# Start of a transformer trunk kernel: order of the first loads and splits changed

### Which function is being tuned?

```python
h = rms_norm(x, attn_norm)
proj = h @ w_in                      # q|k|v, z, a, b, xb, yb, two gates
qkv, z, a, b, xb, yb, gate_gdn, gate_lru = jnp.split(proj, offsets, axis=-1)
o_gdn = gated_deltanet_branch(qkv, z, a, b, ...)      # conv, chunked delta rule
o_lru = rglru_branch(xb, yb, ...)                     # conv, gates, linear scan
merged = sigmoid(gate_gdn) * (o_gdn @ w_branch_gdn) + sigmoid(gate_lru) * (o_lru @ w_branch_lru)
x = x + merged @ w_out
h = rms_norm(x, mlp_norm)
x = x + square(relu(h @ w_up)) @ w_down
return rms_norm(x, final_norm)
```

### What was edited?

A half of piece 0 (the half of k0) is loaded ahead of x, by itself, and ScalarE and VectorE split it by itself; TensorE waits for that half alone before its first product. The loads of x come in parts of 1, 1, 2, 4, 4 and 4 blocks, with the second half of piece 0 and pieces 1 to 5 between them; the other small loads, w_ab among them, come after piece 5. ScalarE rounds four blocks of x in a row, then splits the next piece, then makes the four squares; VectorE makes four remainders, then the weight remainder, then adds four squares. ScalarE begins with a copy of one column that nobody reads.

```diff
-FIRST_SPLITS = {0: 0, 2: 1, 6: 2, 10: 3, 13: 4, 15: 5}
-X_PARTS = (0, 2, 4, 8, 12, 16)
+FIRST_SPLITS = range(2 + KT // WIDE_K)
+X_PARTS = (0, 1, 2, 4, 8, 12, 16)
@@ SyncE
             sp.dma_start(par[:, :], par_in).then_inc(par_loaded, 16)
+            sp.dma_start(raw(0)[:, 0:HALF], w_stream[0, :, 0, 0:HALF]).then_inc(w_first_loaded, 16)
             for t in range(len(X_PARTS) - 1):
                 ksl = slice(X_PARTS[t], X_PARTS[t + 1])
                 sp.dma_start(x_raw[:, ksl, :], x_t[:, ksl, :]).then_inc(x_loaded[t], 16)
-                if t < 2:
-                    load(t)
+                if t == 2:
+                    sp.dma_start(raw(0)[:, HALF:PIECE], w_stream[0, :, 0, HALF:PIECE]).then_inc(w_loaded[0], 16)
+                if 2 <= t <= 4:
+                    load(t - 1)
+                if t == 4:
+                    load(4)
+            load(5)
+            sp.dma_start(w_ab[:, :], w_ab_in).then_inc(w_ab_loaded, 16)
             sp.dma_start(conv_par[:, :], conv_par_in).then_inc(conv_par_loaded, 16)
-            sp.dma_start(w_ab[:, :], w_ab_in).then_inc(w_ab_loaded, 16)
             sp.dma_start(token_mask[:, :], token_mask_in).then_inc(mask_loaded, 16)
-            for n in range(2, RAW):
+            for n in range(len(FIRST_SPLITS), RAW):
                 load(n)
@@ TensorE
-                    elif part == 0:
+                    elif n == 0 and part == 0:
+                        pe.wait_ge(w_first_split, 1)
+                    elif part == (2 if n == 0 else 0):
                         pe.wait_ge(w_split, SPLIT_INDEX[n] + 1)
@@ ScalarE
             act.wait_ge(eps_ready, 1)
+            run(r_bcol[:, :], eps[:, :], ACT.Copy)
+            act.wait_ge(w_first_loaded, 16)
+            run(w_hi[:, 0, 0:HALF], raw(0)[:, 0:HALF], ACT.Copy).then_inc(w_first_hi, 1)
             act.wait_ge(par_loaded, 16)
-            for k in range(KT):
-                if k in X_PARTS:
-                    act.wait_ge(x_loaded[X_PARTS.index(k)], 16)
-
-                run(act_hi[:, k, :], x_raw[:, k, :], ACT.Copy, scale=par[:, R_ATTN + k:R_ATTN + k + 1])\
-                    .then_inc(act_hi_ready, 1)
-                if k >= 2:
-                    act.wait_ge(sq0_used, k - 1)
-                run(sq0[:, k % 2, :], x_raw[:, k, :], ACT.Square).then_inc(sq0_ready, 1)
-                if k in FIRST_SPLITS:
-                    split(FIRST_SPLITS[k])
+            for k0 in range(0, KT, WIDE_K):
+                for k in range(k0, k0 + WIDE_K):
+                    if k in X_PARTS:
+                        act.wait_ge(x_loaded[X_PARTS.index(k)], 16)
+
+                    run(act_hi[:, k, :], x_raw[:, k, :], ACT.Copy, scale=par[:, R_ATTN + k:R_ATTN + k + 1])\
+                        .then_inc(act_hi_ready, 1)
+                if k0 == 0:
+                    landed_wait(act, 0)
+                    run(w_hi[:, 0, HALF:PIECE], raw(0)[:, HALF:PIECE], ACT.Copy).then_inc(w_hi_ready, 1)
+                split(1 + k0 // WIDE_K)
+                for k in range(k0, k0 + WIDE_K):
+                    if k >= 2:
+                        act.wait_ge(sq0_used, k - 1)
+                    run(sq0[:, k % 2, :], x_raw[:, k, :], ACT.Square).then_inc(sq0_ready, 1)
+            split(1 + KT // WIDE_K)
@@ VectorE
-            for k in range(KT):
-                dve.wait_ge(act_hi_ready, k + 1)
...
-                if k in FIRST_SPLITS:
-                    split(FIRST_SPLITS[k])
+            dve.wait_ge(w_first_hi, 1)
+            tt(w_lo[:, 0, 0:HALF], raw(0)[:, 0:HALF], w_hi[:, 0, 0:HALF].bitcast(F32), ALU.subtract).then_inc(w_first_split, 1)
+            dve.wait_ge(par_loaded, 16)
+            for k0 in range(0, KT, WIDE_K):
+                for k in range(k0, k0 + WIDE_K):
+                    dve.wait_ge(act_hi_ready, k + 1)
+                    stt(out=act_lo[:, k, :], in0=x_raw[:, k, :], scalar=par[:, R_ATTN + k:R_ATTN + k + 1],
+                        in1=act_hi[:, k, :].bitcast(F32), op0=ALU.mult, op1=ALU.subtract).then_inc(act_ready, 1)
+                if k0 == 0:
+                    dve.wait_ge(w_hi_ready, 1)
+                    tt(w_lo[:, 0, HALF:PIECE], raw(0)[:, HALF:PIECE], w_hi[:, 0, HALF:PIECE].bitcast(F32), ALU.subtract)\
+                        .then_inc(w_split, 1)
+                split(1 + k0 // WIDE_K)
+                for k in range(k0, k0 + WIDE_K):
+                    dve.wait_ge(sq0_ready, k + 1)
+                    if k == 0:
+                        nc.vector.tensor_copy(sq_sum[:, :], sq0[:, 0, :]).then_inc(sq0_used, 1)
+                    else:
+                        dve.wait_ge(sq0_used, k)
+                        tt(sq_sum[:, :], sq_sum[:, :], sq0[:, k % 2, :], ALU.add).then_inc(sq0_used, 1)
+            split(1 + KT // WIDE_K)
```

More of the change, by code:

```diff
@@ L465, in build_program @@
         group_loaded = [sem(f"group_loaded{s}") for s in range(GROUPS_LAND)]
-        w_hi_ready = sem("w_hi_ready")
+        w_hi_ready, w_first_loaded, w_first_hi, w_first_split = (sem("w_hi_ready"), sem("w_first_loaded"), sem("w_first_hi"),
+                                                                    sem("w_first_split"))
         w_split = sem("w_split")
```

### Where does the old version spend its time?

The page is one execution under the profiler, slowest core; times in us unless marked ns, Lnnn a source line. Parts: engine busy times, 40 slices in busy tenths (PEclk is TensorE's granted clock), DMA queues, the critical chain, the costliest instruction groups (busy, mean ns, idle before and its releaser), DMA issues.

```text
span 1049.1 us, 13983 instructions; the slowest of 8 cores (1042.6 to 1049.1 us)
## 1 busy us (share of the span) xinstructions
PE 880.9 (84%) x5802; PEld 480.1 (46%) x5802; DVE 389.2 (37%) x686; ACT 254.0 (24%) x378; POOL 17.1 (2%) x48
## 2 busy tenths in 40 slices
PE   4998999999999999999999998666666666666676
PEld 3677877766565566666764433121111111111122
DVE  4678665656465767766655201000000000000001
ACT  4556223332131154433433201111111100000000
POOL 2000100000000000000000000000000000000000
PEclk9999999999999999999999999999999999999999
DMA  9663467768887767868999999999999999999995
GB/s 274 161 211 101 113 136 184 202 155 240 184 230 160 184 188 216 212 168 225 264 328 338 334 291 340 338 337 336 341 343 323 341 341 335 337 338 341 343 338 202
DMA packets 69359, 272.15 MB, mean 259 GB/s; under 512 B 8592, under 2 KB 27024, under 8 KB 47536
## 3 DMA queue, kind: packets, MB, share of 16 engines
q1 hardware_dynamic: 67952, 266.99, 83.9%
q0 software_dynamic: 1344, 4.26, 1.0%
HBM read 266.45 MB, written 4.78 MB: 259 GB/s over the span
## 4 chain that ended last, share of the span: by engine, by line
PE 49%; DMA 41%; DVE 6%; issue 1%; ACT 1%; SPq 1%; DVEq 0%; ACTq 0%
PE ps L820 23%; DMA w_more<-w_stream_in 19%; DMA w_raw<-w_stream_in 15%; PE ps L849 13%; PE ps L856 5%; DMA w_late<-w_stream_in 4%; PE ps L861 4%; DMA w_early<-w_stream_in 3%; DVE y_t L1317 1%; PE ps L1016 1%; PE ps L1012 1%; PE ps L999 1%; SPq L680 1%; PE ps L991 1%; DVE w_lo L1308 0%
## 5 line engine op out<-in xcount | busy, mean ns | idle before, releaser
L820 PE MATMUL ps<-act,w_hi 128*128 128x512 f32 x768 | 259.1, 419 | 17.9 <-DVE w_lo L1308 13.9
L820 PEld LDWEIGHTS ps<-act,w_hi 128*128 128x128 f32 x768 | 140.8, 193 | 60.7 <-issue 24.5
L1644 DVE TENSOR_TENSOR x<-x,ps 128x256 f32<-128x256 f32 x8 | 3.4, 422 | 417.0 <-PE ps L856 417.0
L820 PE MATMUL ps<-act,w_lo 128*128 128x512 f32 x384 | 154.2, 402 | 0.0
L849 PE MATMUL ps<-w_raw,own_f 128*64 128x512 f32 x416 | 99.9, 600 | 0.0
L849 PE MATMUL ps<-w_more,u_f 128*64 128x512 f32 x256 | 62.8, 606 | 33.5 <-DMA w_more<-w_stream_in 33.4
L820 PEld LDWEIGHTS ps<-act,w_lo 128*128 128x128 f32 x384 | 73.7, 192 | 17.8
L849 PE MATMUL ps<-w_more,gate 128*64 128x512 f32 x224 | 55.2, 604 | 25.5 <-DMA w_more<-w_stream_in 25.5
L1308 DVE TENSOR_TENSOR w_lo<-w_raw,w_hi 128x1024 fp32r<-128x1024 f32 x42 | 51.3, 1222 | 45.3 <-ACT w_hi L1065 45.1
L849 PE MATMUL ps<-w_raw,gate 128*64 128x512 f32 x192 | 47.7, 605 | 23.8 <-DMA w_raw<-w_stream_in 23.8
L1231 ACT ACTIVATE own_sum<-ps 128x512 f32<-128x512 f32 x16 | 9.5, 597 | 230.9 <-PE ps L849 230.9
(11 more groups left out here) (272 smaller groups left out, 1014.6 us busy)
## 6 DMA issues: line engine op xcount, KB each, us to landing
w_more<-w_stream_in SPq DMA_DIRECT2D x80, 1024.0 KB, 9.3
w_raw<-w_stream_in SPq DMA_DIRECT2D x126, 512.0 KB, 7.8
w_raw<-w_stream_in SPq DMA_DIRECT2D x57, 1024.0 KB, 9.3
w_late<-w_stream_in SPq DMA_DIRECT2D x20, 1024.0 KB, 9.2
w_early<-w_stream_in SPq DMA_DIRECT2D x20, 512.0 KB, 7.7
w_early<-w_stream_in SPq DMA_DIRECT2D x10, 1024.0 KB, 9.1
kv_scratch<-s_t POOLq DMA_DIRECT2D x16, 256.0 KB, 5.8
x_raw<-x_t_in SPq DMA_DIRECT2D x3, 1024.0 KB, 15.1
```

The lines of the kernel that those rows point to most:

```text
L820: mm = nc.tensor.matmul(ps[:, bank, :], wt[:, SPLIT_INDEX[n] % SPLIT, w], a[:, k, :], start=first and kk == 0 and i == 0, stop=last and kk ...
```

### How long did it take before?

| what | value |
|---|---|
| three timed runs | 1046.97, 1068.64, 1112.42 us |
| profiled execution | 1050.79 us, span 1049.1 us |
| spans of the cores | 1042.6 to 1049.1 us |
| busy: PE, VectorE, ScalarE | 880.9, 389.2, 254.0 us |
| DMA over the span | 259 GB/s |
| DMA, 10 to 20 us and 20 to 30 us | 336 and 297 GB/s |
| PE busy, 0 to 12 us | 0.07 us |
| PE busy, 25 to 29 us | 0.60 us |
| PE busy and DMA share, 611 to 1049 us | 296.49 of 438 us, 0.97 |

### Faster or slower?

Change in run time: -0.6%.

The changed kernel takes 0.994 of the time before, with an interval of 0.9913 to 0.9967, and in a second comparison 0.9947 (0.9931 to 0.9964). Its median is 1042.24 us. The median before, 1068.07 us over six runs, contains runs in which a die ran at a lower clock, and is not what the ratio compares; the others of before in the first comparison, the profiled one among them, took 1046.97 to 1050.79 us. So the gain is near 6 us, 5.5 us by the second comparison (0.0053 x 1046.15).

A forecast was written before the change was run, and what follows sets the result against it. TensorE was taken to wait at the start for data prepared by ScalarE and VectorE. Piece 2 some 5 us earlier, plus 1 to 2 us of clock, against a possible microsecond's wait: about 6 us off about 1048, so 1042 us, 1036 to 1048.

The forecast's parts named there:

- the place of piece 2 in the queue of loads: Start: piece 2, queued ahead of half of x, is split in time; TensorE reaches it some 5 us earlier than 28.76.
- The clock: Stretch from 29 to 62 us, at 0.93 of full clock after the stop: about 1 to 2 us may come back.
- the wait for VectorE: Pieces 3 or 4: VectorE's work comes in one lump before a split, so one may wait a microsecond.
- the early start: Start of TensorE: first product near 9 us instead of 11.93, second of the two pieces ending near 23.5 us.
- forecast period: VectorE at the start: 4 x 0.746 + 1.223 + 4 x 0.68 us = 6.9 us per four blocks.
- The sum: Whole start: earlier piece 2 and returned clock, less the wait for VectorE, give about 6 us.
- the way to the end: After the start: PE is busy 397 of 400 us from 120 to 520 us, so everything after moves with the gain.
- The way to a slower kernel: VectorE's lumps delay pieces 3 to 5 and the norm, cancelling the early start; with clock dips, 1049 us. No separate chance given.

### Why the prediction had the time right and one of its reasons wrong

**The cause of the gain is the place of piece 2 in the queue of loads.** Before, it stood behind all of x and three small loads, so ScalarE began to round it at 25.73 us (core 4) and TensorE stood still for 3.61 us in the mean of the cores. With the loads reordered alone, the kernel took 0.9959 of the time before (0.9946 to 0.9973) and TensorE reached its wait near 60 us 5.3 us earlier. With everything else of the change kept and only the old order of the loads put back, the ratio was 1.0003 (0.9993 to 1.0013). The prediction named this cause, and put TensorE at piece 2 some 5 us earlier than 28.76 us. It misread the row in one point: the product at 28.76 us is not the first of piece 2 but the 46th of the 48 of the first two pieces. Its block of x waited on ScalarE behind the rounding of piece 2. Piece 2 itself began at 30.27 us in the mean of the cores before and at 23.69 us after, 6.6 us earlier.

**The clock came back as foreseen.** It had expected 1 to 2 us from the slower clock that followed the stop. Seven of the eight cores ran products at half rate for 3.0 to 5.9 us after the stop (core 4 was granted 0.76 from 29 to 36 us); the eighth did not. From the end of the stop to the end of the wait near 60 us it needed 30.00 us, the other seven 31.67 us in the mean. That is 7/8 x 1.67 = 1.5 us in the mean of all. With the stop, 3.6 + 1.5 = 5.1 us, which is by how much the new order of loads alone shortened the time from the first product to the wait near 60 us (from 48.37 to 43.26 us); the other 0.2 us of its 5.3 is an earlier first product. The levels are 1.2 and 2.4 GHz; the Trainium skill ("TensorE: Matmul & The Clock Gate", "Part 1: The HAM clock gate") says that the gate follows how busy the array has just been. That the rate fell behind a stop, and stayed up in all cores from 18 to 45 us once there was none, agrees with it; that one core of eight kept full rate after the same stop shows that it is not certain each time.

**The step that failed is the wait for VectorE, and with it the worth of the early start.** The prediction led from a first product near 9 us to two pieces ending near 23.5 us, and took off "a microsecond" because piece 3 or 4 may wait for its split. The first part came about: the first product at 9.35 us in the mean, where it had been at 12.27, and the two pieces ended at 23.8 us. But the wait was put too small. VectorE needs 6.79 us for four blocks and a piece, as forecast (6.9 us), TensorE 5.60 us for a piece, so a piece that waits begins some 1.2 us late, and on 12 of 16 cores in two executions of the changed kernel both pieces waited, not one of them; on the other four it was piece 4 alone. The early start was run against the changed kernel without it (no early half piece, no single blocks, no moved table load), in the same rounds: the first product fell back from 8.83 to 11.97 us, and the kernel took 1040.16 us against 1040.32. Of the lead of 3.1 us, 0.8 was gone when piece 2 began, and the two waits of pieces 3 and 4 took 2.2 more, which left 0.1 us at piece 4 and nothing at the end. A TensorE that starts 3 us later does not catch up with VectorE: on 15 of 16 cores in two executions it never waited at these pieces. The 0.8 us went in the first two pieces, where products ran at half rate and waited for loads and splits; those two causes were not separated.

One term of the forecast period stands in no row that was shown with it, the 0.68 us of an addition of squares; the trace before has it:

```profile
L1670 DVE TENSOR_TENSOR rstd<-rstd,sq 128x512 f32<-128x512 f32 x15 | 10.3, 684 | 0.0
```

**The sum came out, in part by luck, and the way to the end was right.** Forecast were 6 us from about 1048 us; the comparisons gave 0.994 and 0.9947, 5.5 to 6.3 us. Up to the wait near 60 us the gain of 5.9 us in the mean is made up as follows: piece 2 began 6.6 us earlier where some 5 were forecast, 1.2 us of slow clock after it fell away (of the 1.5 us above, 0.3 lie ahead of piece 2), and the waits of pieces 3 and 4 took back 1.8 us where one was forecast. The last two are the 30.37 us before and the 31.03 us after from piece 2 to that wait, each beside the 29.20 us of the kernel with the loads alone, which had neither slow clock nor wait there. Two errors of size offset each other. TensorE was busy 397 of 400 us from 120 to 520 us in both kernels, so an earlier start passes through. The way to a slower kernel, lumps on VectorE that delay the norm, did not come about: with the old order of the engines put back in the changed kernel, the wait near 60 us ended at 54.23 us, against 54.72 in the changed kernel.

### What carries over to other kernels?

At the start of a kernel, find the load whose landing TensorE waits for last, not the first one: here piece 2, queued behind 2 MB of x that was not needed yet (blocks 8 to 15) and three small loads, was worth most of the gain (4.3 of 5.5 us with the new order of loads alone, none without it), and in the changed kernel the 3.1 us of earlier first product were worth nothing that could be measured. An early first product pays only if every feeder behind it keeps up, so compare the period of each engine for a piece with TensorE's own (here 6.8 us of VectorE against 5.6 us) before shortening the lead-in. The wait that a trace names can be one step away from its cause: TensorE stopped for a block of x whose load had long landed, because ScalarE had the rounding of the late piece ahead of it. And a stop of TensorE may cost more than its length: 3.6 us of standing still came with another 1.5 us at the slower clock.

### What was unexpected of the hardware?

With the same program, the first product of the changed kernel came at 7.43 us on core 4 and at 11.45 us on core 0 of one execution; before, the cores were within 0.91 us (11.74 to 12.65). The load of the first half piece was issued between 1.26 and 1.27 us on every core, and its rounding, which waits for it alone, began at 4.17 us on core 4, at 6.37 us on core 0 and at 8.07 us on core 5. What decides which core's small load lands first was not looked into. At the end of the wait near 55 us cores 4 and 0 were 0.73 us apart.

In the changed kernel's profiled execution the first phase of products at half rate lasted from 3.3 us (core 7, from 10.30 us, no wait in it) to 8.6 us (core 1, from 8.38 us, with one wait of 0.66 us in it). It is read from the pairs of products, 1.05 us where they later take 0.63; the profile's clock row says 1.00 there.

How often a wait was followed by half clock differed with its length. Over the 64 cores of the eight profiled executions, it followed none of the 27 waits of 0.8 to 1.0 us between 18 and 110 us, and 25 of the 64 waits of 2.0 us that end near 55 or 60 us, and after the stop for piece 2 (3.15 to 6.95 us, in the two kernels with the old order of loads) it came on 15 of 16 cores.
